# Hybrid encoder layer on one core: the decay chain of linear attention moved to the start of each head, a unit's query/key preparation moved among the blocks of the unit before

## The chip, the cores and the metric

The kernel runs on one core of one Trainium2 chip. The metric is the device time of one launch in microseconds (us), the median of several runs. Five engines work beside each other, each through its own list of instructions in order, and they wait for one another by semaphores: TensorE (PE, matmuls), VectorE (DVE), ScalarE (ACT), GpSimd (POOL) and SyncE (SP); POOL and SP issue nearly all DMAs here.

## The reference

One encoder layer over two sequences with the same weights (1024 and 256 tokens of 1024 channels), float32. The part that the change touches is the first half of the layer:

```python
h = rms_norm(x, norm_mix_g); z = h @ w_in            # one projection, 11 kinds of columns
# branch A: gated linear attention, 4 heads, dk 128, dv 256, forward and backward
la_f = log_sigmoid(gaf @ gla_wa2_f + gla_ba_f) / 16  # and la_b: the decays, from a rank-16 part of z
b = cumsum(la)                                       # per chunk
o = tril((q*exp(b)) @ (k*exp(-b)).T) @ v + (q*exp(b)) @ S
S = exp(b_last) * S + (k*exp(b_last - b)).T @ v
o_a = rms_norm(o_f + o_b, gla_norm_g) * silu(gg)
# branch B: dilated window attention, 3 groups x 4 heads, hd 128, 10 query blocks of 128 each
qa, ka = rms_norm(aq, g), rms_norm(ak, g)
o_g = softmax(qa @ ka.T * hd**-0.5 - slope*dist, within the window) @ va
o_att = sum over g of softmax(lse)_g * o_g           # the combination
x = x + (sigmoid(gate_a) * (o_a @ w_a) + sigmoid(gate_b) * (o_att @ w_b)) @ w_out
```

Then come an MLP (relu squared, width 4096) and a gated projection of per-layer embeddings; the change leaves them alone.

## The kernel before, in words

Every float32 product is made of three matmuls on a high and a low half of each operand (act_hi*w_hi, act_lo*w_hi, act_hi*w_lo: lines 1284 to 1286). Such a triple for one of 8 channel tiles and one chunk of tokens is a **step**. Chunks are 512, 512 and 256 tokens, in PSUM banks 0, 1, 2. One tile of 128 output columns is a **slot** of 24 steps (8 for each chunk). The weights of a slot come from one raw buffer (`w_raw`, loaded by SP), are split by ACT (`split_high`, line 1744) and DVE (`split_low`, line 2333) into one of two pairs of buffers, and only then is the next slot's load issued.

At the start the hidden state is turned and split, and the values of both branches (`values_tile`, 50 tiles, lines 1362 to 1364) are projected. The loop over heads starts ahead of them: in head 0 the values are made at tick 24, so that ticks 0 to 23 of head 0 are issued before them on every engine.

**The four heads** follow. A head has 13 slots (keys and queries of the three groups, linear-attention key and query, gates), 312 steps. All else that a head does is woven between the steps by a clock written out by hand: every engine runs `for tick in range(TICKS)`, and each piece of work names its tick. A tick is no time; it only sets the order on each engine. `steps_to(tick)` says how many steps PE has issued by then: 1 a tick up to `LEAD` = 72, then 240 steps over the other 360 ticks (0.667 a tick). What is woven in:

- **A unit** is one attention group of a head; unit g starts at tick 72 (g+1), and its own times (`tau`) count from there. *Preparation*: ACT squares keys (tau -40) and queries (-23), DVE folds each square from 128 to 32 partitions in two additions (lines 2406, 2408), ACT copies the fold (1818), DVE subtracts (2412); at -9 PE sums the squares by matmul into banks 3, 4, 7 (1413); at -7 ACT makes the root as exp(-0.5 ln) (1822, 1824); at -3 DVE multiplies keys and queries by it, four instructions (2429). *Blocks*: 10 blocks, one each `BSTEP` = 4 ticks, the first at tau 12: scores (1382), minimum with bias on DVE (2451), exp on ACT (1829), turned by PE one block later (1390), copied by ACT (1837), times values another block later (1401), copied out by DVE (2458). At the end the statistics are turned (1428) and stored.
- **The weights of the combination** at tick 269: small operations on DVE and ACT, stored to DRAM by POOL (1076) and loaded back, spread over all partitions, as three rows (1081). DVE multiplies the three outputs by them and adds (**combination**, tick 283, eight instructions, lines 2526 to 2530), POOL stores the result. It lands in the row that the linear attention's output needs, and the evacuation of slot 10 waits for it.
- **The decay chain**, two directions: low-rank matmul (1440, ticks 268, 275), bias on ACT (1853), -|y| on DVE (2502), exp and ln on ACT (1858, 1862), then at 292 and 313 the scan on DVE: subtraction, running sum, two differences (2509, 2513, 2518, 2521); exps of it on ACT (1870 to 1872, ticks 314, 328), products with query and key (2535, ticks 328, 335), and at 341 the key decayed to its chunk's end (2540).
- **The linear attention**, ten positions of 6 ticks from `T_GLA` = 352, its first matmuls (1453) at 348; the output's norm after `T_OUT` = 412: squares (1885), their sum by PE at 423 (1465), root, product; `head_done` ends the head.

After the heads come four more gate slots, the branch projections, and the rest of the layer.

## Time and profile before

| | |
|---|---|
| median of 3 runs | 2701.24 us (2701.16 to 2701.86) |
| profiled execution | 2701.32 us, of it 2699.7 us from the first instruction to the last |
| PE busy | 2565.1 us (95%) |
| DVE, ACT, POOL busy | 1550.1, 1084.4, 316.5 us |
| mean granted TensorE clock | 0.976 of full |

The profile comes from one execution. A PE row's duration holds the matmul's way through the array, and matmuls overlap: the pace of PE is read from start to start. "Idle" is time in which no matmul is under way. The granted clock is the share of full speed (2.4 GHz) that the chip gave TensorE; 0.50 is 1.2 GHz.

### The profile page before, as it was taken

To read this page: it belongs to the slowest core of one execution; us is meant where nothing else is said; L and a number is where in the kernel's file an instruction comes from. 1 tells how busy PE (TensorE), PEld (TensorE's weight loads), DVE (VectorE), ACT (ScalarE), POOL (GpSimd) and SP (SyncE) were. 2 spreads that over 40 slices of the span, in tenths; PEclk is the share of its full clock that TensorE was granted. 3 is DMA by queue.
4 is the path that set the end of the run, shared out by engine and by line. 5 is a ranking of instruction groups with operands and counts; after the bars stand their busy time and mean duration, and the time that the engine had idled before them with its cause. 6 is when DMAs were issued, how large, how long until landed. Compare 5 with 4: busy or idle time off the path is not lost.

```text
span 2699.7 us, 37706 instructions
## 1 busy us (share of the span) xinstructions
PE 2565.1 (95%) x14835; PEld 2320.2 (86%) x14835; DVE 1550.1 (57%) x2262; ACT 1084.4 (40%) x1730; POOL 316.5 (12%) x519
## 2 busy tenths in 40 slices
PE   7999998899889988999889999999999999999999
PEld 6888877787778776887778888899999999999998
DVE  5100055645565456545654335498888886777888
ACT  5211154434443444345424334453333333333564
POOL 4010211010100011011101001101111120000000
PEclk9999999899989999999999999999999999999999
DMA  5222213321431233024306223324434574424302
GB/s 174 78 80 81 70 26 34 102 68 37 35 102 48 57 27 110 26 71 35 107 20 249 95 96 118 108 88 140 150 129 131 187 280 160 150 99 147 102 1 86
DMA packets 194673, 263.46 MB, mean 98 GB/s; under 512 B 15848, under 2 KB 153648, under 8 KB 194512
## 3 DMA queue, kind: packets, MB, share of 16 engines
q0 software_dynamic: 42416, 162.39, 20.3%
q1 hardware_dynamic: 150240, 98.33, 12.7%
q8 instruction: 110, 1.80, 0.3%
q10 hardware_dynamic: 1856, 0.53, 0.1%
q14 instruction: 51, 0.42, 0.1%
HBM read 182.88 MB, written 78.13 MB: 97 GB/s over the span
## 4 chain that ended last, share of the span: by engine, by line
PE 75%; DVE 13%; issue 5%; ACT 4%; DMA 3%; POOL 0%; SPq 0%; DVEq 0%; ACTq 0%; POOLq 0%
PE banks L1284 9%; PE banks L1286 9%; PE banks L1285 9%; PE banks L1673 6%; PE banks L1675 6%; PE banks L1674 6%; PE banks L1598 4%; PE banks L1596 4%; PE banks L1597 4%; PE banks L1362 3%; PE banks L1364 3%; PE banks L1363 3%; DVE work L2429 3%; DMA work<-weight_scratch 1%; PE banks L1485 1%
## 5 line engine op out<-in xcount | busy, mean ns | idle before, releaser
L1284 PE MATMUL banks<-act_hi,w_hi 128*128 128x512 f32 (+1 forms) x1728 | 647.8, 375 | 14.5 <-DVE w_lo L2333 14.5
L1285 PE MATMUL banks<-act_lo,w_hi 128*128 128x512 f32 (+1 forms) x1728 | 626.6, 363 | 0.0
L1286 PE MATMUL banks<-act_hi,w_lo 128*128 128x512 f32 (+1 forms) x1728 | 626.2, 362 | 0.0
L1284 PEld LDWEIGHTS banks<-act_hi,w_hi 128*128 128x128 f32 x1728 | 337.3, 195 | 59.1 <-DVE w_lo L2333 15.6
L1286 PEld LDWEIGHTS banks<-act_hi,w_lo 128*128 128x128 f32 x1728 | 336.5, 195 | 50.1
L1285 PEld LDWEIGHTS banks<-act_lo,w_hi 128*128 128x128 f32 x1728 | 338.1, 196 | 42.7
L1673 PE MATMUL banks<-op,ring 128*128 128x320 f32 x1088 | 337.1, 310 | 2.4 <-issue 2.4
L1675 PE MATMUL banks<-op,ring 128*128 128x320 f32 x1088 | 336.2, 309 | 0.0
L1674 PE MATMUL banks<-op,ring 128*128 128x320 f32 x1088 | 336.2, 309 | 0.0
L1673 PEld LDWEIGHTS banks<-op,ring 128*128 128x128 f32 x1088 | 204.3, 188 | 3.2 <-issue 3.1
L1674 PEld LDWEIGHTS banks<-op,ring 128*128 128x128 f32 x1088 | 204.3, 188 | 0.3 <-issue 0.2
L1675 PEld LDWEIGHTS banks<-op,ring 128*128 128x128 f32 x1088 | 204.3, 188 | 0.0
L2333 DVE TENSOR_TENSOR w_lo<-w_raw,w_hi 128x1024 fp32r<-128x1024 f32 x82 | 96.3, 1175 | 180.7 <-ACT w_hi L1744 180.0
L1957 ACT ACTIVATE work<-banks 128x512 f32<-128x512 f32 x156 | 80.8, 521 | 192.9 <-PE banks L1286 186.1
L1362 PE MATMUL banks<-val_hi,act_hi 128*128 128x512 f32 x400 | 155.7, 389 | 1.5 <-DVE val_lo L2616 1.5
L1363 PE MATMUL banks<-val_lo,act_hi 128*128 128x512 f32 x400 | 155.6, 389 | 0.0
L1364 PE MATMUL banks<-val_hi,act_lo 128*128 128x512 f32 x400 | 155.6, 389 | 0.0
L1596 PE MATMUL banks<-x_pieces,ring 128*128 128x320 f32 x488 | 151.1, 310 | 0.0
L1597 PE MATMUL banks<-x_pieces,ring 128*128 128x320 f32 x488 | 150.8, 309 | 0.0
L1598 PE MATMUL banks<-x_pieces,ring 128*128 128x320 f32 x488 | 150.8, 309 | 0.0
L1829 ACT ACTIVATE pr<-pr,st 128x192 f32<-128x192 f32 (+2 forms) x120 | 53.3, 444 | 182.3 <-DVE st L2451 180.3
L2139 ACT ACTIVATE ring<-w_raw 128x512 fp32r<-128x512 f32 x88 | 55.4, 631 | 171.2 <-PE banks L1675 123.0
(384 smaller groups left out, 4869.8 us busy)
## 6 DMA issues: line engine op xcount, KB each, us to landing
operand_scratch<-work POOLq DMA_DIRECT2D x112, 320.0 KB, 2.5
op_f<-operand_scratch POOLq DMA_DIRECT2D x28, 1280.0 KB, 7.0
w_raw<-in_w_in_dram SPq DMA_DIRECT2D x56, 512.0 KB
w_raw<-in_w_mlp_dram SPq DMA_DIRECT2D x48, 512.0 KB, 5.5
values_scratch<-val_out POOLq DMA_DIRECT2D x50, 256.0 KB, 2.3
val_raw<-in_w_in_dram SPq DMA_DIRECT2D x10, 1024.0 KB, 7.4
work<-gate_scratch POOLq DMA_DIRECT2D x16, 640.0 KB, 5.4
gate_scratch<-work POOLq DMA_DIRECT2D x15, 640.0 KB, 3.2
```

The costliest lines, as they stand in the source:

```text
L1284: nc.tensor.matmul(out, wh, rh, start=first and k == 0, stop=False, skip_group_check=True)
L1285: nc.tensor.matmul(out, wh, rl, start=False, stop=False, skip_group_check=True)
L1286: mm = nc.tensor.matmul(out, wl, rh, start=False, stop=k == kt - 1, skip_group_check=True)
L1362: nc.tensor.matmul(out, act_hi[:, k, tok], wh, start=k == 0, stop=False, skip_group_check=True)
L1363: nc.tensor.matmul(out, act_hi[:, k, tok], wl, start=False, stop=False, skip_group_check=True)
L1364: mm = nc.tensor.matmul(out, act_lo[:, k, tok], wh, start=False, stop=k == KT - 1, skip_group_check=True)
L1596: nc.tensor.matmul(out, wh, hi[:, j, :], start=a == 0, stop=False, skip_group_check=True)
L1597: nc.tensor.matmul(out, wh, lo[:, j, :], start=False, stop=False, skip_group_check=True)
L1598: return nc.tensor.matmul(out, wl, hi[:, j, :], start=False, stop=a == 3, skip_group_check=True)
L1673: nc.tensor.matmul(out, wh, xh, start=opens and a == 0, stop=False, skip_group_check=True)
L1674: nc.tensor.matmul(out, wh, xl, start=False, stop=False, skip_group_check=True)
L1675: mm = nc.tensor.matmul(out, wl, xh, start=False, stop=a == 3, skip_group_check=True)
```

## The change

1. The tick grid is drawn anew: 406 ticks instead of 432, with a table of rates; some weight splits and evacuations get ticks of their own.
2. The decay chain's matmuls, bias, exp, ln and scans move from the end of a head to its start (ticks 4 to 14, second scan at 62). Their rank-16 weights are loaded and split at the end of the head before (tick 330). In head 0, which has none before it, the load stands on POOL's list behind the constants, ahead of the values' stores; the split stands at tick 12 and the chain's matmuls at tick 26. -|y| is no DVE instruction any more: ACT reads the matmul's result a second time with Abs and gives exp the scale -1.
3. A block has 5 ticks instead of 4. The preparation of units 1 and 2 is spread over tau -62 to 0, among the blocks of the unit before; the sum of squares and the roots are cut into three pieces each, the four products by the root into single ticks. Unit 0 keeps its place, its products are at -4.
4. The combination is cut into eight pieces of single ticks (293 to 297), behind the decays' exps (280, 285), products (285, 289) and key ends (292). The linear attention starts at 328.
5. Rows move so that these lives don't overlap (Y_ROW, B_ROW, Q_ROW, K_ROW, E_ROW, ONES_ROW, SQ_ROW, slot 8's row); one of two value loads is issued earlier.

```diff
-    TICKS, LEAD = 432, 72
+    STEPS_AT = ((0, 0), (84, 84), (134, 112), (156, 134), (206, 162), (228, 184), (288, 216), (324, 252), (388, 292), (406, 312))
+    TICKS = STEPS_AT[-1][0]
-        return tick if tick <= LEAD else LEAD + (tick - LEAD) * (24 * SLOTS - LEAD) // (TICKS - LEAD)
+        for (t0, s0), (t1, s1) in zip(STEPS_AT, STEPS_AT[1:]):
+            if tick <= t1:
+                return s0 + (tick - t0) * (s1 - s0) // (t1 - t0)
+    SPLIT = {{2: 60, 4: 106, 6: 178, 8: 245}.get(t, tick_of(24 * t) + 1): t for t in range(SLOTS)}
...
-        T_BLOCK, BSTEP = 11, 4
-        T_WA2 = 100
-        T_STAT = T_BLOCK + BSTEP * BLK
-        T_LR, T_Y, T_ABS, T_EXP, T_LN = (268, 275), (272, 280), (274, 282), (277, 285), 286
-        T_SCAN, T_DECAY, T_QK, T_KEND = (292, 313), (314, 328), (328, 335), 341
-        T_CW, T_COMBINE = 269, 283
+        T_BLOCK, BSTEP = 11, 5
+        T_STAT = T_BLOCK + BSTEP * (BLK - 1) + 2
+        T_WA2, T_LR, T_Y, T_EXP, T_LN, T_SCAN = 330, (4, 9), (5, 10), (6, 11), 12, (14, 62)
+        T_WA2_0, T_LR_0, T_Y_0, T_EXP_0, T_LN_0, T_SCAN_0 = 12, (26, 31), (27, 32), (28, 33), 34, (36, 62)
+        T_BIAS = -12
+        UNIT_TICKS_0 = ((-40, -23), (-37, -37, -20, -20), (-31, -16), (-28, -13), (-11, -10, -9), (-8, -8, -7), (-4, -4, -4, -4))
+        UNIT_TICKS = ((-62, -33), (-58, -53, -28, -23), (-48, -18), (-43, -13), (-10, -10, -9), (-9, -9, -8), (-5, -4, -1, 0))
+        T_DECAY, T_QK, T_KEND = (280, 285), (285, 289), 292
+        T_CW, T_COMBINE = 277, (293, 293, 294, 294, 295, 295, 296, 297)
-        T_GLA, GSTEP = 352, 6
+        T_GLA, GSTEP = 328, 6
...
+            pool.wait_ge(wa2_zero, 1)
+            pool.sem_inc(pool_passed, 1)
+            load_decay(0)
             for i in range(VBLOCKS * NT):
...
-                if tick == T_WA2:
-                    act.wait_ge(head_loaded, 64 * (h + 1))
-                    act.wait_ge(lr_done, 2 * h + 1)
+                if (h == 0 and tick == T_WA2_0) or (h + 1 < H and tick == T_WA2):
+                    n = h if tick == T_WA2_0 else h + 1
+                    act.wait_ge(head_loaded, 64 * (n + 1))
+                    act.wait_ge(lr_done, 2 * n + 1)
...
+                    if h == 0 and d == 0:
+                        for stored in val_stored:
+                            act.wait_ge(stored, VAL_STORED)
+                    if d == 1:
+                        act.wait_ge(head_done, h + 1)
+                        act.wait_ge(oa_stored, 32 * h + 16)
                     act.wait_ge(lr_done, 2 * h + d + 2)
                     for c, (t0, tw) in enumerate(CHUNKS):
                         ins = A(ar[:, Y_ROW[d], t0:t0 + tw], bank[(3, 4, 7)[c]][:, 0:tw], ACT.Identity, bias=ba[:, d:d + 1])
+                    for c, (t0, tw) in enumerate(CHUNKS):
+                        ins = A(ar[:, B_ROW[d], t0:t0 + tw], bank[(3, 4, 7)[c]][:, 0:tw], ACT.Abs, bias=ba[:, d:d + 1])
                     ins.then_inc(y_read, 1)
...
-                if tick in T_ABS:
-                    d = T_ABS.index(tick)
-                    dve.wait_ge(y_read, 2 * h + d + 2)
```

`load_decay(h)` issues four small DMAs on POOL (two rank-16 weight pieces, two biases); `load_decay(h+1)` stands on POOL's list ahead of the combined output's store. `T_SS`, the ticks of the sum of squares, and the other tuples of `UNIT_TICKS` are, in order: square, four folds, copy, subtraction, three sums, three roots, four products.

## Rows read from the trace of the kernel before

**Rows 1.** The page: span, and section 1 (busy us, share, instructions).

```profile
span 2699.7 us, 37706 instructions
PE 2565.1 (95%) x14835; PEld 2320.2 (86%) x14835; DVE 1550.1 (57%) x2262; ACT 1084.4 (40%) x1730; POOL 316.5 (12%) x519
```

**Rows 2.** Waits of PE, whole span: total us, times, longest.

```profile
PE banks L1382 <- DVE work L2429: 43.1, 12, 3.7
PE banks L1453 <- DVE work L2540: 34.8, 4, 9.4
PE banks L1284 <- DVE w_lo L2333: 14.5, 5, 4.0
...
PE banks L1465 <- DVE oq_parts L2563: 9.0, 4, 2.2
PE banks L1401 <- DVE work L2458: 5.8, 12, 0.6
```

**Rows 3.** Window of head 1: length; busy PE, PEld, DVE, ACT, POOL; PEclk, DMA share, GB/s.

```profile
640.00:916.00 276.00, 249.76 (x1352) 215.75 (x1352) 149.12 (x251) 120.09 (x223) 32.34 (x48) 0.94 0.29 59
```

**Rows 4.** Windows of head 1's six stretches at clock 0.50 (two, and the sum).

```profile
798.10:808.34 10.24, 4.59 (x20) 4.50 (x21) 6.12 (x6) 0.38 (x1) 0.00 (x0) 0.50 0.01 3
862.95:866.36 3.41, 3.41 (x16) 3.22 (x16) 3.31 (x4) 3.32 (x5) 0.00 (x0) 0.50 0.02 5
sum 34.14, PE 26.05 PEld 22.24 DVE 21.93 ACT 5.46 POOL 0.93; mean PE 4.34 PEld 3.71 DVE 3.65 ACT 0.91 POOL 0.15
```

**Rows 5.** Timeline of PE, undisturbed: start, duration, line, shape.

```profile
858.37 0.28 PE L1284 MATMUL banks<-act_hi,w_hi 128*128 128x256 f32 x1
858.72 0.28 PE L1284 MATMUL banks<-act_hi,w_hi 128*128 128x256 f32 x1
...
868.62 0.39 PE L1284 MATMUL banks<-act_hi,w_hi 128*128 128x512 f32 x1
869.30 0.39 PE L1284 MATMUL banks<-act_hi,w_hi 128*128 128x512 f32 x1
```

**Rows 6.** DVE by line, head 1 (640 to 916): busy us, mean ns.

```profile
L2333 DVE TENSOR_TENSOR w_lo<-w_raw,w_hi 128x1024 fp32r<-128x1024 f32 x13 | 15.9, 1224 | 18.4 <-ACT w_hi L1744 18.3
L2429 DVE SCALAR_TENSOR_TENSOR work<-work,g_q 64x1280 f32<-64x1280 f32 x7 | 10.8, 1549 | 0.2
...
L2535 DVE TENSOR_TENSOR work<-work 128x1280 f32<-128x1280 f32 x4 | 6.0, 1490 | 0.1
...
L2513 DVE TENSOR_TENSOR_SCAN work<-work 128x1280 f32<-128x1280 f32 x2 | 5.7, 2825 | 0.1
```

**Rows 7.** ACT by line, head 1 (640 to 916).

```profile
L1822 ACT ACT_TABLE_LOAD x3 | 3.8, 1283 | 0.1
L1824 ACT ACT_TABLE_LOAD x3 | 3.8, 1283 | 0.1
L1824 ACT ACTIVATE work<-work 128x1280 f32<-128x1280 f32 x3 | 3.8, 1275 | 0.0
...
L1853 ACT ACTIVATE work<-banks,ba 128x512 f32<-128x512 f32 (+1 forms) x6 | 3.2, 610 | 0.0
```

**Rows 8.** Timeline of DVE at the end of head 1.

```profile
754.25 0.29 DVE L2451 CUSTOM_DVE_ANT_0 pr<-banks,bias_b 128x128 f32<-128x128 f32 x1 [1.40 <-PE banks L1382]
...
759.12 0.20 DVE L2496 TENSOR_TENSOR cw<-cw 128x30 f32<-128x30 f32 x1
...
771.43 6.05 DVE L2526 TENSOR_TENSOR work<-work 128x1024 f32<-128x1024 f32 x6 [5.39 <-DMA work<-weight_scratch]
```

**Rows 9.** Timelines of POOL and DVE at the start.

```profile
50.37 4.60 DVE L2616 TENSOR_TENSOR val_lo<-val_raw,val_hi 128x2048 fp32r<-128x2048 f32 x2 [0.70 <-ACT val_hi L1915]
...
55.95 0.29 POOL L969 CAST mask_b<-const_tmp 128x128 uint8<-128x128 f32 x1
```

**Rows 10.** DMA issues: count, KB each, median us from issue to landing.

```profile
oa_scratch<-work POOLq DMA_DIRECT2D x8, 640.0 KB, 5.1
ba<-in_gla_ba_b_dram POOLq DMA_DIRECT2D x4, 0.5 KB, 6.2
```

More of the change, by code:

```diff
@@ L106, in encoder, with evacuation_ticks @@
     assert steps_to(TICKS) == 24 * SLOTS
-    EVACUATED = {tick_of(8 * q + 7) + 1: divmod(q, 3) for q in range(3 * SLOTS)}
-    SPLIT = {tick_of(24 * t) + 1: t for t in range(SLOTS)}
+    LATEST = {(4, 0): 131, (6, 0): 203}
+    def evacuation_ticks():
+        at = {}
+        for q in range(3 * SLOTS):
+            t, c = divmod(q, 3)
+            tick = max(tick_of(24 * t + 8 * c + 7) + 1, LATEST.get((t, c), 0), max(at, default=0) + 1)
+            at[tick] = (t, c)
+        return at
+    EVACUATED = evacuation_ticks()
+    SPLIT = {{2: 60, 4: 106, 6: 178, 8: 245}.get(t, tick_of(24 * t) + 1): t for t in range(SLOTS)}
     with ExitStack() as ctx:
@@ L1058, in _ @@
                 nc.gpsimd.memset(carry[:, :, 0:1], 0.0).then_inc(carry_ready, 1)
+                load_v(h, 0)
+                pool.wait_ge(prep_d, 6 * h + 2)
+                pool.sem_inc(pool_passed, 1)
+                nc.gpsimd.memset(carry[:, :, 0:1], 1.0).then_inc(pool_own, 1)
+                pool.wait_ge(pool_own, own.value())
+                pool.sem_inc(pool_passed, 1)
+                nc.gpsimd.memset(carry[:, :, P - 1:P], 0.0).then_inc(carry_ready, 1)
+                load_v(h, 1)
                 store_stats(h, 0)
@@ L1098, in _ @@
                 pool.sem_inc(pool_passed, 1)
-                load_gv(h, 0)
                 for j in (1, 2):
@@ L2458, in unit_steps @@
                     v_.tensor_copy(q, like(bank[6][:, 0:P], q)).then_inc(o_read, 1)
+                if tau in t_norm:
+                    if tau == t_norm[0]:
+                        dve.wait_ge(r_ready, u + 2)
+                    for i in range(4):
+                        if t_norm[i] == tau:
+                            e, p0 = i // 2, 64 * (i % 2)
+                            zz, gain = ((kz, g_k), (qz, g_q))[e]
+                            ins = v_.scalar_tensor_tensor(out=zz[p0:p0 + 64, :], in0=zz[p0:p0 + 64, :],
+                                                          scalar=gain[p0:p0 + 64, g:g + 1], in1=ar[64 * e:64 * e + 64, 1, :],
+                                                          op0=ALU.mult, op1=ALU.mult)
+                            if i % 2:
+                                ins.then_inc(qk_ready, 1)
                 if tau == T_STAT + 2 and g < 2:
```

247 lines of the change are left out of this document (132 added, 115 removed).

## The prediction
> **What bounds the kernel now.** I read the page first, then who PE waited for, then the clock in windows, then the other engines around each wait. PE is busy for 2565.1 of 2699.7 us, DVE for 57% of the span [rows 1]: whatever is won must be won on PE, and can only come from its idle 134 us and from slow matmuls. The waits [rows 2] put 100 us of that idle time into the four heads: 43.1 us ahead of a unit's first scores (12 waits, one for each unit, for the products by the root), 34.8 us ahead of the linear attention (4 waits, one for each head, for the decayed key), 9.0 us ahead of the sum of squares of its output, and 14.5 us for low halves of weights, nearly all of it four waits of 3 to 4 us, one in each head, where DVE has the combination ahead of the split. The fifth kind, 5.8 us in 12 waits inside blocks, is small change.
>
> The second loss is the clock. Head 1 takes 276 us, of which PE is busy 249.8, at a granted clock of 0.94 [rows 3]. Six stretches of it are at 0.50, the lower of the two levels (1.2 against 2.4 GHz); each begins within a few us of the end of an idle time. They hold 34.14 us, and in 26.05 of them PE was busy [rows 4]: work that takes twice as long as it would have, so 13 us lost in this head. Even the 2.2 us wait for the sum of squares [rows 2] is followed by 3.41 us at 0.50 in which PE was never idle [rows 4]. The busy part is rounded up by how matmul ends are modelled; I take 12 us a head, 48 in all.
>
> So the heads hold 100.4 (43.1 + 34.8 + 9.0 + 13.5) + 48 = 148 us that better order could give back. What a step costs: 0.68 us with 512 tokens, 0.35 with 256, from start to start [rows 5]; a slot of 24 steps is 16 x 0.68 + 8 x 0.35 = 13.7 us. A head without these losses is 276 - 27 - 12 = 237 us or so.
>
> **Units 1 and 2** (first scores, the larger part of 43.1 us). Before, from the sum of squares (tau -9) to the scores (tau 12) there are 21 ticks x 0.667 = 14 steps, 8 to 9 us. The chain beside them is 0.7 (the sum) + 1.28 (table load) + 3 logarithms, 1.8 + 1.28 (table load) + 1.28 (exp) [rows 7] + 4 x 1.55 (products) [rows 6] = 12.5 us: hence waits of up to 3.7. After, from tick 134 to 156 there are 22 steps, 7 small and 15 large: 2.5 + 10.2 = 12.7, with the sum and the last value product 13.7 us. The chain gains one weight split (1.22 [rows 6]) and a copy among the products: 14.1 us. I take 0.5 us of wait for each. The four folds and two subtractions ahead of it now lie singly among the blocks. A block is 2.8 steps, 2.1 us if they are small ones, and its own DVE work is 0.9; with one 1.49 us instruction it is 2.4, which the next block takes up. Unit 0's preparation already ran without such a cover; blocks with folds among them exist before too, and DVE's lateness costs PE 0.6 us at most there [rows 2].
>
> **Unit 0.** The second scan (1.49 + 2.83 + 1.49 + 0.2 = 6.0 us [rows 6]) and a split now stand between its subtraction and its products. From the sum at tick 61 to tick 84 PE has 15 large and 8 small steps, 13.0 us, with the sum 13.7. DVE has bias 0.5, split 1.2, scan 6.0, products 6.2 = 13.9. Wait: 0.2, taken as 0.5. What comes earlier fits: the chain's first half (bias twice 3.7, as Abs is priced like the Identity beside it, 0.61 an instruction [rows 7]; the backward one waits for the output store of the head before, 5.1 us to landing [rows 10]) ends about 19 us into the head, its scan at 25, split and fold follow in time for ticks 48 and 61, with less than 3 us to spare.
>
> **The end of a head.** With the scans gone, nothing of the decay chain but exps, products and key ends is left. From the last block's minimum on, call it 0: weights of the combination ready at 3.4 (before: 759.12 - 754.25 = 4.9 [rows 8], with a copy and more steps between), rows loaded 12.1 later (771.43 - 759.3 [rows 8]) at 15.5. ACT's exps run from 2.1 to 7.2, DVE's four products end at 10.6, a split at 11.8, the key ends at 14.8 (1.49 each [rows 6]). Combination 15.5 + 6.05 [rows 8] + 2 x 1.5 = 24.6, then a split, evacuation, copy and mask: 27.4. PE reaches the first linear-attention block (tick 329) after 8 small steps, a slot, 15 large steps and 2 us of small matmuls, at 28.1. So no wait, with 0.7 us to spare: the 34.8 us go, and so do the split waits, since slot 10's split stands ahead of the combination and slot 11's has 14 ticks after it. The norm's sum: between ticks 388 and 399 PE has 12 large steps, 8.2 us, against 4.4 before; that covers the 2.2 us.
>
> **Left over in steady state.** 0.5 for each of three units, 0.5 for the statistics, turned now only two ticks after the last scores (before four), 1 for in-block lateness, no half-rate stretch: 3 us a head, 12 in all. (Bounds: 0 and, with a half-rate stretch behind each unit's wait, 1.7 + 0.5 for 12 units and the rest, 32.)
>
> **What head 0 pays.** Two costs that no head has before.
> (a) *The start.* The rank-16 weights of head 0 must be there at ACT's tick 12, which stands ahead of the second half of the first values' split (tick 17). POOL issues that load only behind its constants, at 56.2 us [rows 9], four DMAs at 0.6, the last at about 58.5. Landing takes 6.2 us beside other loads [rows 10], less when the queue is empty: 61 to 65. I take 62.5. Then ACT 1.3 (four small copies), 0.6, 1.9, then DVE 2.3 (half of 4.60 for two [rows 9]): 68.5. PE starts the first tile at 52.7 (50.37 + 2.3), does half of it in 2.8, and waits from 55.5: 13 us idle. A half-rate stretch follows; behind the wait for the decayed key it was 10.24 us with 4.59 busy [rows 4], 2.3 us lost; after a wait this long I take 4. In all 17 (bounds: 11 and 22).
> (b) *Behind the values.* The chain can't start before all values are stored, about 4 us after PE's last one. Bias, exp, bias, exp, table load and ln end at about 19 us, the scan at 25, so the second square's fold waits on DVE, and the sum of squares of tick 61 finds its operand at 32.5 while PE is there at 26: 6 us of wait, 1.4 before it for the second low-rank matmul, and 3 for the clock: 10.5 (bounds: 4 and 16).
>
> **The sum.** -148.4 + 12 + 17 + 10.5 = -108.9 us. From the profiled execution's 2701.3 (span 2699.7 and 1.6 around it), which is also the median: 2592.4 us. -|y| (2 x 1.5 us of DVE a head) and the moved stores are on no path; nothing behind the heads changes.
>
> **A rule beside it.** ACT loads a table at the logarithms and again at the exp, three times each in head 1 [rows 7]. The Trainium skill, ScalarE: Activation LUTs, section "Table sets: the hidden batching unit", says that one set holds both functions, so that this pair costs one load; the rows disagree, and decide. By the page the chain to the scores would be 1.28 us shorter and the leftover 12 would be about 6. The same section says that abs is in every set. No row shows an Abs. If it had to be loaded, each direction would gain two loads of 1.28 us [rows 7]; first scan, split and unit 0 would come up to 5 us later than the 3 us to spare: about 2.5 us and a half-rate stretch a head, some +17.
>
> **The rivals.**
> - *No trouble at the start.* The small load is in time, or costs a few us: 2592 - 13 = 2579, and less if head 0 is quick as well. For it: the queue is nearly empty then. Against: POOL's constants alone end after PE's half tile.
> - *The combination comes late.* The whole end of a head has 0.7 us to spare. If the three broadcast rows land 3 us later, PE waits 2.3 us ahead of the linear attention, ACT's evacuation too, and a half-rate stretch follows (2.3): 4 x 4.6, 2611; with 5 us, about 2620. For it: one chain of DMA, 9 us of DVE, ACT, DVE. Against: the rows' path took about the same in each head, and DVE has less ahead of it.
> - *The short waits keep the clock down.* The waits shrink, but one such as the 2.2 us one brings 1.7 us of loss each; three a head, 12 x 1.7 = 20: 2612.
> - *Slower: DVE in the blocks decides.* Each of the ten 1.5 us instructions of a spread preparation stands between two minimums. If PE waited for each in full, 2 units x 10 x 4 heads x 1.5 = 120 us and half-rate stretches between: over 2712. It decides from where a block's DVE work, 0.9 + 1.5, exceeds the block with its slack of one more block, 2.1 + 0.9; it does not, so I give it little. DVE is busy 149 of 276 us [rows 3].
> - *The move does nothing*, the waits only change their names: about 2701.
>
> **How the numbers follow.** Forecast (2578 to 2606) 0.60; no trouble at the start 0.12; late combination 0.16; clock kept down 0.08; slower 0.03; nothing 0.01. The range 2572 to 2628 leaves out the worst of the late combinations, a part of the first rival and both last ones. A change under 0.2% (5.4 us) can't be told from none: faster 0.96, same 0.01, slower 0.03.
>
> **What would show it.** Right: waits of L1382's successor under 10 us in all, of L1453's near 0, none for w_lo inside the heads; clock over 0.98 in heads 1 to 3, which take 240 to 243 us each. One idle of 11 to 17 us at about 55 us, ended by the values' low half, and one of 4 to 7 ahead of the sum of squares in head 0. Wrong: idle time ahead of the linear attention, stretches at 0.50 inside the blocks, or heads over 250 us.

## The result, and the profile after

The changed kernel takes 2571.27 us (median of 4 runs, 2569.94 to 2572.0) against 2701.2 (4 runs, 2697.6 to 2701.86) for the kernel before on the same chip: a ratio of 0.9521, 95% interval 0.9505 to 0.9538, 130 us less. The forecast was 2592.4, in a range from 2572. So sign, mechanism and most of the size were right, and the time lies 21.1 us below the forecast and 0.7 us below the end of the range.

The page of the changed kernel, span and section 1 (answers to [rows 1]): PE does the same 14835 matmuls in 47 us less busy time, and its idle time fell from 134.6 to 51.7 us.

```profile
span 2569.7 us, 37785 instructions
PE 2518.0 (98%) x14835; PEld 2284.8 (89%) x14835; DVE 1538.0 (60%) x2254; ACT 1084.7 (42%) x1746; POOL 315.2 (12%) x519
```

Waits of PE over the whole span of the changed kernel (answers to [rows 2]): total us, times, longest.

```profile
PE banks L1391 <- DVE val_lo L2680: 12.0, 2, 10.4
PE banks L1364 <- issue: 9.1, 1, 9.1
PE banks L1411 <- DVE work L2511: 5.4, 11, 0.7
PE banks L1445 <- DVE sq_parts L2465: 5.0, 1, 5.0
...
PE banks L1313 <- ACT work L2004: 3.3, 3, 1.1
...
PE banks L1472 <- ACT work L1902: 0.8, 1, 0.8
PE banks L1313 <- DVE w_lo L2380: 0.8, 1, 0.8
PE banks L1430 <- ACT prt L1876: 0.7, 4, 0.2
```

Read them against [rows 2]. L1411 is the successor of L1382: the first scores of a unit waited 43.1 us for the normalised products and now wait 5.4, in 11 places of 0.2 to 0.7 us. The waits ahead of linear attention (34.8) and of its sum of squares (9.0) have no row any more, nor has any weight split inside the heads. New are 10.4 of the 12.0 us at L1391 (the second half of the first value tile, held back by head 0's decay weights; the rest was there before), L1445 (head 0's sum of squares) and L1313 <- ACT (the second bank of slot 1, in heads 1 to 3). And L1430, the value products inside the blocks: before they waited 5.8 us for DVE [rows 2] and 2.1 for ACT, 7.9 together; now 0.7. The forecast had called these small change and left them where they were.

Windows of the changed kernel (columns as in [rows 3]): 240 us of head 1, which now takes 239.1 us, the next 240 us, mostly of head 2, and the two half-rate stretches that are left ahead of the output layers.

```profile
640.00:880.00 240.00, 237.06 (x1358) 206.26 (x1357) 147.32 (x249) 120.19 (x229) 32.42 (x48) 1.00 0.32 68
880.00:1120.00 240.00, 237.05 (x1357) 206.23 (x1356) 146.82 (x249) 119.91 (x227) 32.45 (x48) 1.00 0.31 68
...
60.48:70.72 10.24, 4.40 (x10) 3.47 (x11) 2.85 (x3) 3.65 (x6) 0.00 (x0) 0.50 0.00 0
367.68:374.51 6.83, 5.90 (x19) 5.13 (x20) 6.69 (x6) 2.45 (x5) 0.00 (x0) 0.50 0.31 77
```

Where head 1 had 34.14 us at 0.50 [rows 4], heads 1 and 2 have none. From the end of the values to the last head's sum of squares the kernel before had 22 such stretches, 129.7 us long; the changed one has one, of 6.8.

The end of head 1 has the times that the forecast drew. DVE's timeline there, with ACT's copy of the decayed keys (`kdn`) among it (start, duration; answers to the last of [rows 8]):

```profile
735.02 1.23 DVE L2380 TENSOR_TENSOR w_lo<-w_raw,w_hi 128x1024 fp32r<-128x1024 f32 x1
736.16 2.88 DVE L2604 TENSOR_TENSOR work<-work,ebt 128x1280 f32<-128x1280 f32 x2
739.37 5.44 DVE L2586 TENSOR_TENSOR work<-work 128x1024 f32<-128x1024 f32 x6 [0.33 <-DMA work<-weight_scratch]
...
750.84 0.39 ACT L1925 ACTIVATE kdn<-banks 128x256 f32<-128x256 f32 x1 [2.35 <-PE banks L1490]
...
751.70 0.30 DVE L2616 COPY_PREDICATED amat<-mask_b,banks 128x128 f32<-128x128 uint8 x1
```

The combination waits only 0.33 us for its rows and ends at 747.86. The mask is applied at 752.0, and PE's first block of linear attention starts at 752.72, 0.7 us later, the figure that the forecast had. But this isn't the slack of the combination. VectorE is done with combination and split at 749.0 and then stands idle for 2.26 us: the copy and the mask come when they do because PE's first products for that block end at about 750.8. How much slack the combination has can be read from the experiment with the key ends below.

### The profile page after: what moved, and what is told of

It is laid out like the page before. It is cut to its first block, busy times and chain, and to the rows that moved or that the text cites. A ratio compares the mean times of both kernels' runs of the same rounds, so it can differ in the third digit from the quotient of the medians.

```text
span 2569.7 us, 37785 instructions
## 1 busy us (share of the span) xinstructions
PE 2518.0 (98%) x14835; PEld 2284.8 (89%) x14835; DVE 1538.0 (60%) x2254; ACT 1084.7 (42%) x1746; POOL 315.2 (12%) x519
## 3 DMA queue, kind: packets, MB, share of 16 engines
q0 software_dynamic: 42416, 162.39, 21.1%
## 4 chain that ended last, share of the span: by engine, by line
PE 81%; DVE 8%; ACT 4%; DMA 3%; issue 3%; POOL 1%; SPq 0%; ACTq 0%; DVEq 0%; POOLq 0%
PE banks L1313 10%; PE banks L1315 10%; PE banks L1314 10%; PE banks L1706 6%; PE banks L1705 6%; PE banks L1707 6%; PE banks L1630 4%; PE banks L1628 4%; PE banks L1629 4%; PE banks L1391 4%; PE banks L1392 4%; PE banks L1393 4%; DVE work L2511 2%; PE banks L1430 2%; PE banks L1411 1%
## 5 line engine op out<-in xcount | busy, mean ns | idle before, releaser
L1313 PE MATMUL banks<-act_hi,w_hi 128*128 128x512 f32 (+1 forms) x1728 | 631.3, 365 | 4.0 <-ACT work L2004 3.3
L1315 PE MATMUL banks<-act_hi,w_lo 128*128 128x512 f32 (+1 forms) x1728 | 613.4, 355 | 0.0
L1314 PE MATMUL banks<-act_lo,w_hi 128*128 128x512 f32 (+1 forms) x1728 | 612.8, 355 | 0.0
L1313 PEld LDWEIGHTS banks<-act_hi,w_hi 128*128 128x128 f32 x1728 | 327.5, 190 | 47.4 <-ACT work L2004 4.5
L1315 PEld LDWEIGHTS banks<-act_hi,w_lo 128*128 128x128 f32 x1728 | 326.6, 189 | 47.1
L1314 PEld LDWEIGHTS banks<-act_lo,w_hi 128*128 128x128 f32 x1728 | 327.7, 190 | 41.3
L1391 PE MATMUL banks<-val_hi,act_hi 128*128 128x512 f32 x400 | 156.8, 392 | 12.0 <-DVE val_lo L2680 12.0
L2680 DVE TENSOR_TENSOR val_lo<-val_raw,val_hi 128x2048 fp32r<-128x2048 f32 x10 | 22.9, 2292 | 174.1 <-ACT val_hi L1962 174.1
```

What stands on the lines that cost most here:

```text
L1313: nc.tensor.matmul(out, wh, rh, start=first and k == 0, stop=False, skip_group_check=True)
L1314: nc.tensor.matmul(out, wh, rl, start=False, stop=False, skip_group_check=True)
L1315: mm = nc.tensor.matmul(out, wl, rh, start=False, stop=k == kt - 1, skip_group_check=True)
L1391: nc.tensor.matmul(out, act_hi[:, k, tok], wh, start=k == 0, stop=False, skip_group_check=True)
```

## The experiments

All times are medians in us. Kernels timed together share their runs of the kernel before, whose median was between 2699.4 and 2699.9 in these sessions.

### The start: head 0's decay weights

Head 0's four small DMAs were issued ahead of POOL's constants:

```diff
+            pool.wait_ge(wa2_zero, 1)
+            pool.sem_inc(pool_passed, 1)
+            load_decay(0)
             ... (POOL's constants)
-            load_decay(0)
```

> The changed kernel, with head 0's four small loads (rank-16 weights and biases) issued by POOL ahead of its constants instead of behind them; nothing else. Theory: PE's 10.4 us wait ahead of the second half of the first values tile, and the half-rate stretch behind it, come from ACT's wait for these loads alone. They would then land at about 42 us, before ACT asks for them at 50.5: the 10.4 us go but for about 1 us (four small copies ahead of the split), the stretch at 0.50 goes too: 11 to 13 us less, 2559 us. Rival: the wait moves to something else that is late at the start (POOL's constants 2.4 us later, the values' raw load): 4 us less or none.

Measured: 2559.45 (2558.95 to 2559.92), ratio 0.9477 [0.9461, 0.9492]; 11.8 us less than the changed kernel. The wait at L1391 falls from 12.0 us to 2.3, and the stretch of 10.24 us at 0.50 is gone. So the price of the start was that load; the waits in the heads are the same to 0.1 us.

### Head 0 behind the values

To this, the split of head 0's decay weights at tick 20, and its two scans among the blocks of units 0 and 1:

```diff
-        T_WA2_0, ... T_SCAN_0 = 12, ... (36, 62)
+        T_WA2_0, ... T_SCAN_0 = 20, ... (136, 208)
```

(and POOL's second value load ahead of its wait for the first scan).

> The changed kernel with head 0's decay weights loaded ahead of the constants (as in the experiment before), the low-rank split of head 0 at tick 20 instead of 12, and head 0's two decay scans at ticks 136 and 208, among the blocks of units 0 and 1, instead of 36 and 62. Theory: in head 0 the 5.0 us wait for the sum of squares, the 0.8 us wait for the second low-rank product and the half-rate stretch of 6.8 us after them (worth some 3 us) come from the scans that stand ahead of the folds on VectorE; with the scans later they go, 5.0 + 0.8 + 3, and 2 more at the split: 2559.5 - 10 = about 2550 us, 2547 to 2554. Rival: the wait comes from ScalarE's absolute values and logarithms of the same chain, which stay where they are; then the 5 us remain and it is 2557 to 2560.

Measured: 2557.44 (2555.61 to 2560.47), ratio 0.9477 [0.9463, 0.9492]. The wait for the sum of squares fell from 5.0 to 1.8, and in the profiled execution, the fastest of the four, the half-rate stretch went; yet the median fell only 2.0 us. Neither theory's waits came: the scans did cause 3.2 of the 5.0 us, but not all of it, and the 0.8 us for the second low-rank product stayed. The time is in the rival's range without the rival's reason. What came back, all in head 0, is 1.0 us at the first scores and 1.6 us inside a block. The second isn't a lump ahead of a minimum: the nearest scan ended 24 us before it. ACT waited for the next weights:

```profile
420.33 1.06 ACT L1777 ACTIVATE w_hi<-w_raw 128x1024 fp32r<-128x1024 f32 x1 [2.81 <-DMA w_raw<-in_w_in_dram]
```

Their load was issued at 405.61, 1.9 us behind POOL's loads of the values, and the split found it landed only at 420.33, 14.7 us later. In the kernel with the early decay load alone the same two loads stand 6.1 us apart, and ACT splits 11.8 us after the issue without a wait. The edit moved both the scans and a value load; which of them brought the two loads together isn't separated.

### What a long wait costs at the clock

The key-end products of each head were made five times over, so that linear attention is late again:

```diff
                 if tick == T_KEND:
                     dve.wait_ge(prep_a, 6 * h + 7)
+                    for again in range(8):
+                        ... the same product, direction again % 2, then a wait for it
```

> The changed kernel with the key-end products of each head (2 x 1.44 us on VectorE) made five times over instead of once, 8 further instructions of 1.44 us and a short wait each, 11.5 to 12.5 us, so that linear attention's first matmuls wait again. Nothing else changes. VectorE has its last sum ready at 747.9 in head 1, TensorE's first such matmul starts at 750.0 with no wait: so each head gets a wait of 9.5 to 11 us, 38 to 44 in all. Theory A (the prediction's price of the clock: a long wait at linear attention is followed by half-rate stretches, 10.24 + 3.41 us in a head before, in which about 6 us of work is lost): 4 x 10.2 + 4 x 6 = 65 us, about 2636, 2626 to 2645. Rival B (the clock's loss was that of all waits together, one wait a head in an otherwise full stream costs only itself): 2609 to 2615.

Measured: 2610.45 (2609.1 to 2612.25), ratio 0.9672 [0.9657, 0.9687]; 39.2 us more than the changed kernel. Timeline of PE in head 1 with what it waited for, and the window of the half-rate stretch behind it (there is one such stretch in each head):

```profile
759.56 0.71 PE L1485 MATMUL banks<-work 128*128 128x128 f32 x4 [1.18 <-DVE work L2610]
768.73 2.07 PE L1517 MATMUL banks<-work,kdn 128*128 128x256 f32 x4 [6.16 <-ACT kdn L1925]
...
765.44:772.27 6.83, 3.54 (x12) 3.18 (x13) 5.34 (x9) 2.10 (x6) 1.07 (x2) 0.50 0.41 113
```

ACT's timeline there shows what PE waited for:

```profile
767.80 0.60 ACT L2004 ACTIVATE work<-banks 128x512 f32<-128x512 f32 x1 [13.79 <-DVE work L2594]
768.29 0.38 ACT L1925 ACTIVATE kdn<-banks 128x256 f32<-128x256 f32 x1
```

The evacuation of slot 10 waits for the end of the combination, and the copy of the decayed keys stands behind it. PE started its block 0.96 us after the combination's end at 767.77; in the changed kernel that takes 4.86 us (747.86 to 752.72). So the combination could have ended 3.9 us later there without a wait.

The waits are 29.4 us in all (4.7 at L1485, 24.7 at L1517), not the 38 to 44 of the expectation, which took PE's first products for a block as the place that waits for all of VectorE's work; the combination is needed only steps later. That leaves 39.2 - 29.4 = 9.8 us, 2.5 a head, beyond the waits themselves. From one output's sum of squares to the next, heads 1 to 3 take 9.8 us more each, which gives the same 2.5. In the stretch PE is busy for 3.54 us at half rate, 1.8 us lost; the rest of the 2.5 is not accounted for. The time is inside rival B's range (2609 to 2615), but by luck: B had priced 38 to 44 us of waits at nothing more, and its rule (a wait costs only itself) would give 2601 for the 29.4 that came. So B's rule falls, and so does A's price of 6 us a head: this wait costs itself and some 2 us at the clock. The 48 us of the forecast stand for 22 stretches, 2.2 each, and agree with this.

### Where the steps lie

Flat step rate behind tick 84 (3.5 steps a block instead of 2.8, and no more between the units):

```diff
-    STEPS_AT = ((0, 0), (84, 84), (134, 112), (156, 134), (206, 162), (228, 184), (288, 216), ... (406, 312))
+    STEPS_AT = ((0, 0), (84, 84), (406, 312))
```

> The changed kernel, with one rate of steps from tick 84 on (0.708 a tick) instead of the table: 15.6 steps between two units instead of 22, 40 instead of 47 from the last scores to the linear attention, 7.8 instead of 12 ahead of the output's sum of squares. Theory (the steps' places pay for the scores' and the end of head's waits): about 4 to 5 us ahead of each first scores of units 1 and 2 (36), 3 to 4 ahead of the linear attention (14), 1.5 ahead of the sum of squares (6), and half-rate stretches behind them, granted clock of the heads back to 0.95 or 0.96: 2640 to 2670 us. Rival (the order of work, the moved decay chain and the early preparation, is enough by itself): within 20 us of 2571.

Measured: 2617.67 (2616.14 to 2620.38), ratio 0.9696 [0.9679, 0.9712]; 46.4 us more than the changed kernel. L1411 waits 23.0 us (11, longest 3.3), L1497 (the sum of squares of the output) 7.5, and nine half-rate stretches stand where there were two. The direction is the theory's, its size was too large (2640 to 2670 expected); the rival's 20 us are passed too. Nothing like the 14 us ahead of linear attention came (L1517 waits 2.5 in 4 places). The placing of the steps is worth a third of the whole gain.

One step moved the other way, out of the blocks of units 0 and 1 and between the units:

```diff
-    ... (134, 112), (156, 134), (206, 162), (228, 184) ...
+    ... (134, 111), (156, 134), (206, 161), (228, 184) ...
```

> The changed kernel with one projection step of units 0 and 1's blocks moved to the stretch between the units (111 and 161 instead of 112 and 162 steps at ticks 134 and 206: 2.7 instead of 2.8 a block). The changed kernel waits 5.4 us in 11 places for the normalised products before the first scores, and 0.7 us within the blocks. Theory A (it is the lumps on VectorE that made waits within the blocks, so fewer steps there cost nothing while preparation is spread evenly): 8 of the 11 waits of 0.5 to 0.7 us are covered by the 0.68 us step, in-block waits stay under 2 us, 2571 - 4 = 2567, 2565 to 2569. Rival B (the blocks need their 2.8 steps for the chain minimum, exponential, transpose): in-block waits come back at 0.3 to 0.6 us in most of 80 blocks, 20 us or more, 2585 or above.

Measured: 2567.93 (2566.05 to 2568.37), ratio 0.951 [0.9497, 0.9523]; 3.3 us less than the changed kernel, as A said. L1411 fell from 5.4 us in 11 places to 1.7 in 3, L1430 rose from 0.7 to 1.8. With 2.7 steps a block, near the 2.67 of the kernel before, the waits in the blocks come back by 1.1 us of 7.2, so their absence isn't owed to the number of steps. Whether it is owed to the five ticks of a block isn't tested: the kernel before with 2.8 steps in its four ticks has no measured time, and no run has the changed kernel with four ticks.

### What empties the waits inside the blocks

The changed kernel, with units 1 and 2 prepared at unit 0's ticks, that is late and with both folds together:

```diff
-        T_SS, T_SS_0 = UNIT_TICKS[4], UNIT_TICKS_0[4]
+        T_SS, T_SS_0 = UNIT_TICKS_0[4], UNIT_TICKS_0[4]
...
-                t_sq, t_fold, t_cp, ... = UNIT_TICKS if g else UNIT_TICKS_0
+                t_sq, t_fold, t_cp, ... = UNIT_TICKS_0
```

> The changed kernel, with the preparation of units 1 and 2 at the times of unit 0 (square -40, -23, both folds of a pair in one tick at -37, -20, and so on; products at -4): late and in lumps again, under the new rate of steps. Theory A (what went beside the forecast is the 8 us of small waits inside blocks, because folds now lie singly): waits for DVE's copies inside blocks come back, from 0.7 us to 5 or 8 us in all, and the time is 5 to 10 us longer, 2577 to 2581. Theory B (they went because a block has 2.8 steps in five ticks instead of 2.67 in four): they stay under 2 us, and the time within 3 us. Both expect the waits for first scores to stay at 4 to 7 us in all: what brought those down is the 22 steps between two units, not the early preparation. If instead the early preparation did, they come back with 20 us or more and half-rate stretches: over 2600 us.

Measured: 2600.41 (2599.49 to 2604.86), ratio 0.9634 [0.9618, 0.9651]; 29.1 us more, where 5 to 10 were expected. PE waits of this kernel, then DVE's timeline in head 1, then PE's next value product:

```profile
PE banks L1430 <- ACT prt L1876: 19.1, 11, 2.7
...
PE banks L1430 <- DVE work L2503: 8.6, 8, 1.2
```

```profile
643.45 1.23 DVE L2380 TENSOR_TENSOR w_lo<-w_raw,w_hi 128x1024 fp32r<-128x1024 f32 x1 [1.95 <-ACT w_hi L1776]
644.71 1.49 DVE L2457 TENSOR_TENSOR work<-work 64x1280 f32<-64x1280 f32 x1
646.23 1.48 DVE L2460 TENSOR_TENSOR work<-work 32x1280 f32<-32x1280 f32 x1
647.93 0.42 DVE L2496 CUSTOM_DVE_ANT_0 pr<-banks,bias_w 128x256 f32<-128x256 f32 x1 [0.22 <-DVE work L2460]
...
649.31 0.71 PE L1430 MATMUL banks<-prt,work 128*128 128x128 f32 x4 [2.67 <-ACT prt L1876]
```

Three long operations stand in one lump of 4.3 us ahead of the minimum at 647.93. The exponential, the transpose and the copy are behind that minimum, and PE waits 2.67 us for the copy. This is the keys' pair of folds of a unit, with a weight's low part ahead of it; it stands so in eight places, with waits of 2.0 to 2.7 us. The queries' pair stands alone (3.0 us), in eight places too, with waits of 1.0 to 1.2. In-block waits are 27.7 us against 0.7, 27.0 more; the wait for the sum of squares rose by 1.4, and the first scores wait 1.7 us instead of 5.4, less than the 4 to 7 expected. So the first scores don't need the early preparation. The profiled executions differ by 28.2 us.

The same with two operations in each lump, from the changed kernel, and no other edit: the second fold right behind the first.

```diff
-        UNIT_TICKS = ((-62, -33), (-58, -53, -28, -23), ...
+        UNIT_TICKS = ((-62, -33), (-58, -58, -28, -28), ...
```

> The changed kernel with units 1 and 2's second folds right behind the first (ticks -58, -58, -28, -28 instead of -58, -53, -28, -23): a lump of 3.0 us on VectorE 16 times in the program, in blocks of five ticks, clear of the weights' low parts. Theory A (a lump of 3.0 us ahead of a minimum makes the wait, whatever the ticks a block): the 0.7 us of in-block waits go back to 5 to 8, 2571 + 5 to 8 = 2576 to 2579. Rival B (a block of five ticks and 2.8 steps has the time for two folds; what the kernel before lacked was a step a block at the right place, and what late preparation cost was the third operation, 4.2 us in one lump): in-block waits under 2 us, 2570 to 2573.

Measured: 2581.42 (2579.59 to 2582.03), ratio 0.9561 [0.9548, 0.9575]; 10.1 us more. PE waits of this kernel, then DVE and PE in head 1:

```profile
PE banks L1430 <- ACT prt L1876: 9.8, 12, 1.4
```

```profile
668.51 1.49 DVE L2457 TENSOR_TENSOR work<-work 64x1280 f32<-64x1280 f32 x1
670.03 1.48 DVE L2460 TENSOR_TENSOR work<-work 32x1280 f32<-32x1280 f32 x1
671.59 0.11 DVE L2494 MEMSET pr<- 128x64 f32 x1
671.71 0.36 DVE L2496 CUSTOM_DVE_ANT_0 pr<-banks,bias_w 128x192 f32<-128x192 f32 x1
...
672.98 0.71 PE L1430 MATMUL banks<-prt,work 128*128 128x128 f32 x4 [1.39 <-ACT prt L1876]
```

The waits rose by 9.1 us, the median by 10.1 and the profiled execution by 8.3. Theory A holds in half of the places: behind the eight pairs of the keys PE waits, 0.6 to 1.0 us in unit 1 and 1.4 in unit 2, also in a block of five ticks; behind the eight pairs of the queries, the same 3.0 us ahead of a minimum, it doesn't wait at all. What tells the two places apart was not tested. Beside paired folds in the changed kernel, the single ones are worth 10 us.

In the kernel before, the trace tells what stood ahead of each in-block wait. VectorE's timeline in head 1, then PE's:

```profile
711.20 1.48 DVE L2412 TENSOR_TENSOR sq_parts<-work,sq_parts 32x1280 fp32r<-32x1280 f32 x1 [0.73 <-ACT sq_parts L1818]
712.71 0.39 DVE L2458 COPY work<-banks 128x128 f32<-128x128 f32 x1
...
713.24 0.68 PE L1401 MATMUL banks<-prt,work 128*128 128x128 f32 x4 [0.64 <-DVE work L2458]
```

Here it is a single subtraction of 1.48 us, not a pair of folds. Eight waits of this kind (0.4 to 0.6 us) make 4.4 of the 7.9 us; the twelve behind a pair of folds (0.2 to 0.4 us) make 3.6.

Two experiments on the kernel before. First the second fold issued 4 ticks (keys) or 3 ticks (queries) later, then the low parts of the weights moved clear of the folds as well:

```diff
-                if tau in (-37, -20):
+                for i, at_ in enumerate((-37, -33, -20, -17)):   # one fold each
```

```diff
-    SPLIT = {tick_of(24 * t) + 1: t for t in range(SLOTS)}
+    SPLIT = {{4: 102, 6: 174}.get(t, tick_of(24 * t) + 1): t for t in range(SLOTS)}
```

> The kernel before, with the second fold of each pair of a unit's sums of squares issued 4 ticks (keys) and 3 ticks (queries) after the first instead of right behind it; nothing else. The kernel before waits 7.9 us in its blocks (5.8 in 12 for a minimum on VectorE, 2.1 in 8 for the transposed probabilities), the changed kernel 0.7. Theory A: a lump of two folds (3.0 us) on VectorE ahead of a block's minimum makes these waits; single folds take them away: 7.9 to below 2 us, 2700 - 6 to 10, 2689 to 2695. Rival B: they come from four ticks a block instead of five (one step less to cover the chain); then they stay at 6 us or more and the time is within 2 us of 2700.

Measured: 2692.11 (2686.36 to 2701.79), ratio 0.9965 [0.9952, 0.9979]. Less time, but not by the theory: in-block waits are 13.5 us instead of 7.9 (9.2 for ACT's copy, 4.3 for DVE), and the sum of squares waits 6.1. The profiled run was the longest of the five, its span no shorter than before's. In the other four the mean granted clock was 0.981 to 0.985, against 0.978 in it and 0.977 to 0.979 in the kernel before, so their gain goes with the clock; why the clock rose isn't shown. The moved fold had landed right behind the low part of a weight (1.23 us at 658.17, then 1.48 at 659.43): one lump was exchanged for another.

> The kernel before with single folds (as in the experiment before, 2692.1 us, in-block waits of 13.5 us, where the second fold, 1.48 us, came right behind the weights' low part, 1.23 us, at 658.17 and 659.43 us) and with the split of the fifth and seventh slots' weights at ticks 102 and 174 instead of 110 and 182, so that no two of these operations stand one behind the other ahead of a block's minimum. Theory A (any lump of 2.7 to 3 us on VectorE ahead of a minimum makes waits, whatever it is of): in-block waits (for the minimum, the transposed probabilities) fall from 13.5 us to 3 or less, 2692 - 10 = 2682, 2675 to 2688. Rival B (a block of four ticks has too little time for its own chain, also without lumps): they stay at 7 us or more, 2688 to 2700.

Measured: 2729.28 (2726.57 to 2735.61), ratio 1.0118 [1.01, 1.0136]; slower than the kernel before, and both theories missed. Timelines of ACT, DVE and PE in head 1:

```profile
658.98 1.06 ACT L1744 ACTIVATE w_hi<-w_raw 128x1024 fp32r<-128x1024 f32 x1 [1.79 <-PE banks L1286]
660.07 1.23 DVE L2333 TENSOR_TENSOR w_lo<-w_raw,w_hi 128x1024 fp32r<-128x1024 f32 x1 [3.37 <-ACT w_hi L1744]
661.21 0.42 DVE L2456 CUSTOM_DVE_ANT_0 pr<-banks,bias_w 128x256 f32<-128x256 f32 x1
661.67 0.51 ACT L1829 ACTIVATE pr<-pr,st 128x256 f32<-128x256 f32 x1 [0.48 <-DVE st L2456]
...
662.60 0.71 PE L1401 MATMUL banks<-prt,work 128*128 128x128 f32 x4 [3.28 <-ACT prt L1837]
```

The high part of the weight, 8 ticks earlier, found its buffer still in use by PE's matmuls of L1286. ACT stood for 1.79 us before it. The low part stands ahead of the block's minimum on DVE's list, waited 3.37 us for the high part, and only then came the minimum and ACT's exponential; PE waited 3.28 us for what comes out of it, 26.2 us in 8 places. An operation that waits holds back what stands behind it just as a long one does. No experiment shows what would empty the 7.9 us of the kernel before; what the changed kernel shows is that pairs of folds bring waits into its blocks.

### All that pays, together

> The changed kernel with five edits: head 0's decay weights ahead of the constants; its low-rank split at tick 20; its two decay scans at ticks 146 and 218, behind the normalised products of units 1 and 2 and ahead of their first blocks; one projection step more between the units (111 and 161 steps at ticks 134 and 206); and in heads 1 to 3 the logarithms of the decay at tick 16, behind ScalarE's evacuation of the first slot's second bank, instead of 12. The kernel without the last three of these took 2557.4 us with waits of 6.4 us for normalised products, 2.3 within blocks (one of 1.6 at the scan of head 0), 3.3 for the evacuation and 1.8 for head 0's sum of squares. Theory: the moved step takes 3.7 us of the first (as it did alone: 5.4 fell to 1.7, and 2571.3 to 2567.9), the late logarithms all of the third, the later scans 1 to 2 of the second: 2557.4 - 3.5 - 3.3 - 1.5 = 2549, 2547 to 2552. Rival: less slack within the blocks meets the scans' 5.8 us lump, whose delay runs on through the blocks of units 1 and 2: 3 to 6 us more, 2553 to 2557.

Measured: 2564.46 (2562.51 to 2565.73), ratio 0.95 [0.9487, 0.9513], 7.0 us more than the kernel with the late scans, and outside both expectations. DVE's timeline in head 0, then PE:

```profile
405.57 1.23 DVE L2381 TENSOR_TENSOR w_lo<-w_raw,w_hi 128x1024 fp32r<-128x1024 f32 x1
406.72 1.49 DVE L2566 SCALAR_TENSOR_TENSOR work<-work 128x1280 f32<-128x1280 f32 x1
408.24 2.82 DVE L2570 TENSOR_TENSOR_SCAN work<-work 128x1280 f32<-128x1280 f32 x1
411.10 1.49 DVE L2575 TENSOR_TENSOR work<-work 128x1280 f32<-128x1280 f32 x1
...
413.91 0.69 PE L1420 MATMUL banks<-ident,pr 128*128 128x128 f32 x2 [4.98 <-ACT pr L1869]
```

A lump of 7.2 us between the products and the first minimum costs 5.0 us; in the next unit the products and the scan, 10 us in a row, cost 5.2, and half-rate stretches of 3.41 and 6.83 us stand beside these two waits. The late logarithms took away the 3.3 us ahead of bank evacuation and put 3.8 ahead of the sum of squares (5.6 against 1.8): the same chain, waited for at its other end.

Without these two:

> The kernel with the early decay load, the split at tick 20 and head 0's scans at ticks 136 and 208 (2557.4 us), and with it only the one projection step moved between the units (111 and 161 steps at ticks 134 and 206), which alone took 3.4 us from the changed kernel. Scans at 146 and 218 and the logarithms at 16 are left out: the first cost 10.2 us of waits, the second put 1.3 us a head ahead of the sum of squares for the 1.1 it took away. If the gains add: 2554, 2552 to 2556, with 2 us instead of 6.4 of waits for the normalised products. Rival: the scans in head 0 need the step that is moved; then 2556 to 2559.

Measured: 2555.67 (2551.46 to 2556.64), ratio 0.9461 [0.9449, 0.9474]: the lowest median here, 15.6 us below the changed kernel's. Against 2557.44 the gain of 1.8 is less than the 3.3 that the moved step gave alone: first scores wait 2.2 us instead of 6.4, but L1431 waits 5.7 instead of 2.3, one of them 3.9, in head 0. It stands where the 1.6 us stood with the late scans, and for the same reason: ACT waits 4.41 us for the next weights, whose load was issued at 408.39, 14.0 us before. A half-rate stretch of 6.83 us stands beside it. The time is in the range of the first expectation, the waits in head 0 are nearer to the rival. With ranges that touch (2551.5 to 2556.6 and 2555.6 to 2560.5) the two are hardly told apart.

## Why the prediction was 21 us too high

The profiled executions differ by 2701.3 - 2571.3 = 130.0 us, forecast 108.9. Three milestones split that: the end of the values (324.67 us before, 337.59 after), the sum of squares of each head's output (585.11, 861.49, 1137.74, 1414.2 us before; 566.71, 805.85, 1045.17, 1284.25 after), and the end, 1285.5 us after the last of them in both.

```
                                   forecast   measured
start, to the end of the values     +17.0      +12.9
head 0, from there to its sum       -23.6      -31.3   (-34.1 + 10.5)
heads 1 to 3, each                  -34.1      -37.2   (-148.4 / 4 + 3)
behind the heads                      0          0
```

Windows from one sum of squares to the next, head 1, before and after:

```profile
585.11:861.49 276.38, 249.75 (x1353) 215.74 (x1353) 149.52 (x251) 120.08 (x224) 32.35 (x48) 0.94 0.28 59
566.71:805.85 239.14, 236.22 (x1354) 205.55 (x1353) 146.45 (x249) 119.91 (x228) 32.38 (x48) 1.00 0.32 68
```

They split the fall into idle and busy time of PE. Over heads 1 to 3, idle fell by 24.4 us a head where the forecast had 22.1 (25.1 of waits less the 3 left over), and busy time by 12.8 where it had 12. Heads 1 to 3 take 239.1 to 239.3 us, just below the 240 to 243 that were to show the forecast right.

- *What bounds the kernel, and what leaves.* Right. Three of the four waits of the sum are gone and the fourth fell from 43.1 to 5.4; the clock came back with them. That long waits drag the clock down at some 2 us apiece was confirmed by putting one back (2.5 a head). What the move of the decay chain is worth without the new places of the steps isn't separated: no run has the one without the other. The sum took 13.5 us for the split waits of the heads, [rows 2] and its one wait of 0.7 outside them leave 13.8; and it rounded the clock's part down from 13 to 12 a head, where 12.8 came.
- *Units 1 and 2, unit 0.* Right: 0.5 us a wait forecast; measured 0.6 for unit 0 (none in head 0), 0.7 for unit 1 and 0.2 for unit 2. The flat rate shows that the steps between the units do it.
- *The end of a head.* Right that no wait is left, and each time of its sketch came within 1.1 us. The 0.7 us of slack agrees by chance: the forecast hung copy and mask on the combination, but they hang on PE's own products, and the combination has 3.9 us to spare. So the rival of the late combination was priced too high: rows 3 us later would have cost nothing.
- *The start.* Right in place, 13 us of idle forecast against 10.4, and 4 us at the clock against 2.2 (4.40 us busy in the stretch at 60.48). The four DMAs were issued from 55.38 us on instead of 56.2, and from the last issue the forecast gave 4 us to the landing, between an empty queue and the 6.2 of [rows 10]; from the start of that issue it took 3.0, as its row shows, and ACT went on at 60.11 us instead of 62.5:

```profile
ba<-in_gla_ba_b_dram POOLq DMA_DIRECT2D x1, 0.5 KB, 3.0
...
60.11 0.31 ACT L1885 ACTIVATE wa<-wa_raw 32x128 fp32r<-32x128 f32 x1 [9.61 <-DMA ba<-in_gla_ba_b_dram]
```

- *Behind the values.* The waits of 6 and 1.4 us were 5.0 and 0.8, and the half-rate stretch came (6.83 us, 5.90 busy, so 3.0 lost, as forecast): 8.8 us instead of 10.5. (The forecast's own figures, 32.5 less 26, give 6.5 for the first wait.) That is 1.7 of the 7.7 us by which head 0 was forecast too long; 3.1 are those of every head, and the rest of 2.9 stays open.
- *Left over in steady state: this is the step that failed.* It set +12 us (3 a head), of which 1 a head for lateness in the blocks and 0.5 for the statistics, and took the in-block waits that existed, "small change", as a floor. By rows, heads 1 to 3 have 1.5 us each of waits for products and 1.1 for the new evacuation, and lost 1.8 of in-block waits (7.9 to 0.7 over four heads): net +0.8 instead of +3. Neither the lateness nor the statistics' wait came, and the floor went. That is 2.2 of the 3.1 us by which each head was forecast too long; the clock's 0.8 is nearly all of the rest. Why the floor went is shown in part. The change took apart the pairs of folds, and putting them back costs 10.1 us; but in the kernel before such pairs stood ahead of only 3.6 of the 7.9 us. The other 4.4 stood behind a single subtraction, which the changed kernel still has, in blocks of five ticks instead of four, where no in-block wait is over 0.2 us. That the fifth tick does this is my reading; no run tests it.
- *The evacuation wait* (3.3 us) was not foreseen: ACT's bias of the backward direction waits for the output store of the head before, and then the logarithms stand ahead of the bank. It is small, and doing the logarithms later took it away and put 3.8 us ahead of the sum of squares.
- *The Abs.* The forecast had priced a rival by a table load for it. ACT's timeline at the start of head 1 in the changed kernel shows three Abs and the Exp behind them, with no load before either; only the logarithm is led by one:

```profile
584.29 1.64 ACT L1902 ACTIVATE work<-banks,ba 128x512 f32<-128x512 f32 x3
585.96 1.27 ACT L1907 ACTIVATE work<-work 128x1280 f32<-128x1280 f32 x1
587.25 1.28 ACT L1911 ACT_TABLE_LOAD   x1
588.55 2.62 ACT L1911 ACTIVATE work<-work,ones_r 128x1280 f32<-128x1280 f32 x2
```

The Trainium skill, ScalarE: Activation LUTs, section "Table sets: the hidden batching unit", says that abs is in every set; these rows agree.

Its range failed with its centre. The forecast was too long by 4 us at the start and by 17 in the heads (7.7 in head 0, 9.3 in the others). Only the quick start was a rival; that all heads could be shorter was none. The lower bounds that the forecast gives beside its own terms (0 for the leftover, 11 and 4 for head 0's two costs) add up to 2568, below what was measured, but the range ended at 2572. And the leftover's bound was 0, although a wait that exists before can shrink too.

## What to carry to other kernels

Where a pipeline of small blocks shares an in-order engine with long operations, count how many long ones can stand one behind the other ahead of the block's first step: in blocks of five ticks one of 1.5 us was free here, two cost nothing or up to 1.4 us by their place, three 2.0 to 2.7. List every wait of the kernel before, the small ones too, with the instruction that stood ahead of the releaser, and ask of each whether the change moves that instruction: a wait that isn't the aim can leave with the others. And move an operation only to a place where everything that it waits for is ready, and ask what is issued behind it: a low part that waited 3.4 us cost PE 3.3 us each time, and the edit that took away 3.2 us of one wait brought 2.6 us of others.

## What was not expected of the hardware

- How long a wait is does not alone decide whether a half-rate stretch follows. The kernel before has the same wait of 2.24 us ahead of the output's sum of squares in all four heads; in two of them, head 1 among them [rows 4], 3.41 us at 0.50 follow, in the other two none. The kernel with late preparation has the same in-block wait of 2.67 us in all four heads; in head 0 a stretch of 3.41 us begins at its end, in the others none. What tells them apart was not tested.
- In the profiled executions, late preparation cost 28.2 us with 24.7 more of waits in the heads (27.0 in the blocks, 2.3 less elsewhere), paired folds 8.3 with 9.1: in the blocks, a microsecond of wait was about a microsecond of time, against 37.8 for 29.4 where the waits were long ones ahead of linear attention.
